# Routing inside the output projection, item 0 fetched ahead of the item table, keys and values ahead of the mLSTM transposes

### Which function is being tuned?

```python
mix = jnp.concatenate([a_out, m_out], axis=-1) @ w_out[l]
h = layer_norm(DN_ALPHA * h + mix, ln1_g[l], ln1_b[l])
ffn = moe(h, w_router[l], b_router[l], w_gu[l], b_gu[l], w_down[l], b_down[l])
h = layer_norm(DN_ALPHA * h + ffn, ln2_g[l], ln2_b[l])
# moe, cut:
logits = (xf @ w_router + b_router).astype(jnp.float32)
top_v, top_e = lax.top_k(logits, TOP_EXPERTS)
gates = jax.nn.softmax(top_v, axis=-1)
...
gu = xb @ w_gu[e] + b_gu[e]
h = (up + 1.0) * gate * jax.nn.sigmoid(SWIGLU_ALPHA * gate)
y = h @ w_down[e] + b_down[e]
```

### What was edited?

Five things are moved. (1) The key and value matmuls ("kt", "V") run ahead of the mLSTM transposes ("mt") instead of behind them, and both are copied out by VectorE. (2) The router's product gives logits with tokens on partitions, so the transposes "rtt" are gone; picks of a tile follow its logits inside the output projection, and counts and ranks are summed up tile by tile in an eighth PSUM bank; the gates are made in three groups of tiles (0 to 3, 4 to 6, 7). (3) Item 0's slots are marked from the ranks alone, without the table; its two blocks are fetched while the down-bias products of tiles 3 to 7 run, and the table is made behind these. (4) The sum alpha * h + down bias is made in place and stored from `h1all`, without staging buffers; the final LayerNorm's rows are loaded by SyncE's queue. (5) The weight slabs of item 0 are issued at other places in SyncE's order, their high parts are made ahead of the loop, and buffers move in SBUF to make this possible.

```diff
...
         ucT = at("ucT", X + 86, [P, 4, S])
         vaug = at("vaug", X + 102, [P, NT, 4, MD + 1])
         zs = at("zs", X + 118.5, [P, NT, 4, MD])
-        Vn = at("Vn", X + 102, [P, NT, AH * AD])
-        KTr = at("KTr", X + 118.5, [P, 4, S])
+        Vn = at("Vn", 32, [P, NT, AH * AD])
+        KTr = at("KTr", X + 86, [P, 4, S])
         sm = at("sm", X + 134.5, [P, NT, SMALL])
...
-            filled(sp, last_use[5])
-            half_slabs(0, a["w_gu"][0])
-
             filled(sp, ("L", NT * AH - 1, 1))
             copied(sp, ("L", NT * AH - 1, 1))
             for g in range(4):
                 sp.dma_start(h1all[:, 2 * g:2 * g + 2, :], a["x"][:, 2 * g:2 * g + 2, :]).then_inc(xres_in, 16)
             sp.wait_ge(o_full, NT)
+            half_slabs(0, a["w_gu"][0])
             sp.dma_start(bsrc[:, :], a["b_gu"]).then_inc(bias_all_in, 16)
-            for q in range(9, 11):
-                filled(sp, last_use[q - 3])
-                half_slabs(q - NPRE, a["w_gu"][q - NPRE])
             for t in range(NT):
+                if t == 5:
+                    sp.wait_ge(bias_rounded, 3)
+                    sp.dma_start(bias3, bpart[:, :, :].bitcast(f32)).then_inc(bias_out, 16)
+                if t == NT - 1:
+                    for q in range(9, 11):
+                        filled(sp, last_use[q - 3])
+                        half_slabs(q - NPRE, a["w_gu"][q - NPRE])
                 sp.wait_ge(h1_done, t + 1)
-                sp.dma_start(hext[t * P:(t + 1) * P, 0:D], h1all[:, t, :]).then_inc(h_out, 16)
-            sp.wait_ge(bias_rounded, 3)
-            sp.dma_start(bias3, bpart[:, :, :].bitcast(f32)).then_inc(bias_out, 16)
-            sp.wait_ge(gates_done, 1)
-            sp.dma_start(hext[:, D:HROW].rearrange("(t p) e -> p t e", p=P), gates[:, :, :]).then_inc(gate_out, 16)
-            for t in range(NT):
+                sp.dma_start(hext[t * P:(t + 1) * P, 0:D], h1all[:, t, :]).then_inc(h_out[t // (NT - 1)], 16)
+
+            def gates_stored(g):
+
+                lo, hi = GATES[g]
+                sp.wait_ge(gates_done, g + 1)
+                sp.dma_start(hext[lo * P:hi * P, D:HROW].rearrange("(t p) e -> p t e", p=P), gates[:, lo:hi, :])\
+                  .then_inc(gate_out, 16)
+
+            def acc_stored(t):
+
                 sp.wait_ge(acc_half, t + 1)
-                sp.dma_start(acc[t * P:(t + 1) * P, :], accst[:, t % 2, :]).then_inc(acc_out[t % 2], 16)
+                sp.dma_start(acc[t * P:(t + 1) * P, :], h1all[:, t, :]).then_inc(acc_out[t // 4], 16)
+
+            gates_stored(0)
+            acc_stored(0)
+            gates_stored(1)
+            gates_stored(2)
+            for t in range(1, NT):
+                acc_stored(t)
+            sp.dma_start(lnq_g[:, :], a["ln2_g"].partition_broadcast(P)).then_inc(lnq_in, 16)
+            sp.dma_start(lnq_b[:, :], a["ln2_b"].partition_broadcast(P)).then_inc(lnq_in, 16)
 
...
                         ins = pe.matmul(b[:, (h % 2) * 129:(h % 2) * 129 + 129], mqk[:, 2, h, :], mwv[:, h, :],
                                         start=True, stop=True)
                     closes(ins, ("U", c, q))
-            for c in range(NT):
-                b = opened(("mt", c))
-                pe.wait_ge(mout, c + 1)
-                for h in range(MH):
-                    ins = pe.transpose(b[:, h * P:(h + 1) * P], zs[:, c, h, :], ident)
-                closes(ins, ("mt", c))
-
             for j in range(2):
                 copied(pe, ("ct", j))
             for n in range(2):
...
             for t in range(NT):
                 b = opened(("V", t))
                 closes(pe.matmul(b[:, :], cT[:, t * P:(t + 1) * P], w_ukv[:, 1, :], start=True, stop=True), ("V", t))
+
+            for c in range(NT):
+                b = opened(("mt", c))
+                pe.wait_ge(mout, c + 1)
+                for h in range(MH):
+                    ins = pe.transpose(b[:, h * P:(h + 1) * P], zs[:, c, h, :], ident)
+                closes(ins, ("mt", c))
 
             def wide(h):
 
...
-            def mix(t):
-                for n in range(2):
-                    w = slab_ready(6 + n)
-                    b = opened(("mix", t, n))
-                    for k in range(KT):
-                        ins = pe.matmul(b[:, :], catT[:, k, t * P:(t + 1) * P], w[:, k, :],
-                                        start=k == 0, stop=k == KT - 1)
-                    closes(ins, ("mix", t, n))
+            def mix(t, n):
+                w = slab_ready(6 + n)
+                b = opened(("mix", t, n))
+                for k in range(KT):
+                    ins = pe.matmul(b[:, :], catT[:, k, t * P:(t + 1) * P], w[:, k, :], start=k == 0, stop=k == KT - 1)
+                closes(ins, ("mix", t, n))
...
-                    ins = pe.matmul(b[0:NE, 0:P], w_rt[:, k, :], h1T[:, t % 2, k, :], start=k == 0, stop=k == KT - 1)
+                    ins = pe.matmul(b[:, 0:NE], h1T[:, t % 2, k, :], w_rt[:, k, :], start=k == 0, stop=k == KT - 1)
                 closes(ins, ("rt", t))
...
+            def counted_in(t):
+                pe.wait_ge(picks_done, t + 1)
+                if t == 0:
+                    pe.matmul(ps[NB][:, 0:(NT + 1) * NE], cb[:, 0:P], cb[:, P:P + 1].to_broadcast([P, (NT + 1) * NE]),
+                              start=True, stop=False)
+                for u in range(t + 1, NT + 1):
+                    pe.matmul(ps[NB][:, u * NE:(u + 1) * NE], cb[:, 0:P], picks_b[:, t, :],
+                              start=False, stop=False)
+                pe.matmul(ps[NB][:, t * NE:(t + 1) * NE], cb[:, P:2 * P], picks_b[:, t, :],
+                          start=False, stop=t == NT - 1).then_inc(counted, 1)
+
+            def gates_turned(j):
+                pe.wait_ge(gates_done, 2 * j + 1)
+                b = opened(("gt", j))
+                for i in range(4):
+                    ins = pe.transpose(b[0:NE, i * P:(i + 1) * P], gates[:, 4 * j + i, :], ident)
+                closes(ins, ("gt", j))
+
+            def down_bias(t, n):
+                copied(pe, ("gt", t // 4))
+                b = opened(("bd", t, n))
+                closes(pe.matmul(b[:, :], GT[:, t * P:(t + 1) * P], bdown[:, n * 512:(n + 1) * 512],
+                                 start=True, stop=True), ("bd", t, n))
 
             for t in range(NT):
                 copied(pe, ("at", t))
                 copied(pe, ("mt", t))
             for t in range(NT):
-                mix(t)
+                mix(t, 0)
+                if t > 1:
+                    router(t - 2)
+                mix(t, 1)
                 if t:
                     h_turned(t - 1)
                 if t > 2:
-                    router_turned(t - 3)
-                if t > 1:
-                    router(t - 2)
+                    counted_in(t - 3)
+            gates_turned(0)
+            down_bias(0, 0)
+            router(NT - 2)
+            down_bias(0, 1)
+            counted_in(NT - 3)
             h_turned(NT - 1)
-            router_turned(NT - 3)
-            router(NT - 2)
+            counted_in(NT - 2)
             router(NT - 1)
-            router_turned(NT - 2)
-            router_turned(NT - 1)
-            b = opened(("cnt",))
-            pe.wait_ge(picks_done, 1)
-            pe.matmul(b[:, 0:256], cb[:, 0:P], picks_b[:, :, :].rearrange("p t e -> p (t e)"), start=True, stop=True)
-            closes(pe.matmul(b[:, 256:512], cb[:, P:2 * P], picks_b[:, :, :].rearrange("p t e -> p (t e)"),
-                             start=True, stop=True), ("cnt",))
+            for n in range(2):
+                down_bias(1, n)
+            counted_in(NT - 1)
+            for n in range(2):
+                down_bias(2, n)
+
+            def find_slots(item, fill):
+
+                pe.wait_ge(slots_done, item * NT + NT)
+                if fill > 1:
+                    pe.wait_ge(tr_free[0], fill - 1)
+                for b in range(2):
+                    for t in range(NT):
+                        ins = pe.matmul(ps[TR_BANK[0]][:, 4 * b:4 * b + 2], slots[:, t * CAP + b * P:t * CAP + (b + 1) * P],
+                                        cb[:, 2 * P + 2 * t:2 * P + 2 * t + 2], start=t == 0, stop=t == NT - 1)
+                ins.then_inc(tr_full[0], 1)
+
+            for b in TR_BANK:
+                pe.wait_ge(out_of[b], len([1 for v in PLACE.values() if v[0] == b]))
+            find_slots(0, 1)
+            for n in range(2):
+                down_bias(3, n)
+            gates_turned(1)
+            for t in range(4, NT):
+                for n in range(2):
+                    down_bias(t, n)
             b = opened(("items",))
...
+            pe.wait_ge(tokens_in, 1)
+            for pair in range(4):
+                turn(xg, (1, 0), pair, (2, 1, 3, 2)[pair], first=pair == 1)
...
-            for n in range(2):
-                for m in range(4):
-                    copy_out(("kt", m, n), KTr[:, m, n * 512:(n + 1) * 512], filled(act, ("kt", m, n))[:, :])
-
...
```

(291 more changed lines are left out.)

157 lines of the change are left out of this document (40 added, 117 removed).

### Where does the old version spend its time?

One profiled execution on the slowest core, in us unless ns is written; L12 is line 12 of the kernel. 1 busy time (PEld: TensorE's weight loads), 2 busy tenths in 40 slices (PEclk: granted clock), 3 DMA queues, 4 the chain that ended last, 5 costly groups with the idle time before them and its releaser, 6 DMA issues.

```text
span 2427.5 us, 35431 instructions
## 1 busy us (share of the span) xinstructions
PE 2275.2 (94%) x10580; PEld 1678.0 (69%) x10581; DVE 1716.3 (71%) x2864; ACT 1340.8 (55%) x1720; POOL 352.4 (15%) x224
## 2 busy tenths in 40 slices
PE   8999998789999589999999999999999999999992
PEld 3544447568655267888878887888787788888872
DVE  0386795445433666787987888887978978878797
ACT  0368624555321235565775667665756757656575
POOL 0000931200010001010210111110201201101020
PEclk9999999899999589999999999999999999999996
DMA  4100002000203266686996979877978978867785
GB/s 173 70 5 35 1 1 122 1 1 1 96 0 126 98 221 219 225 295 230 348 347 223 326 271 347 309 287 241 337 278 304 358 263 307 313 228 276 259 323 197
DMA packets 80492, 489.27 MB, mean 202 GB/s; under 512 B 12147, under 2 KB 13427, under 8 KB 29331
## 3 DMA queue, kind: packets, MB, share of 16 engines
q1 hardware_dynamic: 67024, 450.06, 50.3%
q0 software_dynamic: 11440, 34.10, 5.8%
q10 hardware_dynamic: 1974, 4.42, 0.6%
HBM read 462.31 MB, written 33.69 MB: 204 GB/s over the span
## 4 chain that ended last, share of the span: by engine, by line
PE 66%; DVE 15%; issue 11%; ACT 4%; DVEq 3%; DMA 1%; ACTq 0%; POOL 0%; POOLq 0%; SPq 0%
DVE wlo L1623 8%; PE ps L812 7%; PE ps L810 7%; PE ps L811 7%; PE ps L538 6%; PE ps L807 6%; PE ps L808 6%; PE ps L549 5%; PE ps L730 5%; PE ps L831 3%; PE ps L712 2%; DVEq L382 2%; PE ps L693 2%; ACT whi L1104 1%; PE ps L700 1%
## 5 line engine op out<-in xcount | busy, mean ns | idle before, releaser
L1623 DVE TENSOR_TENSOR wlo<-raw,whi 128x2048 fp32r<-128x2048 f32 x388 | 886.0, 2288 | 251.0 <-ACT whi L1104 210.3
L1104 ACT ACTIVATE whi<-raw 128x2048 fp32r<-128x2048 f32 x388 | 743.0, 1916 | 356.9 <-PE ps L812 332.0
L812 PE MATMUL ps<-whi,xlo 128*128 128x512 f32 x1024 | 399.6, 390 | 0.0
L811 PE MATMUL ps<-wlo,xhi 128*128 128x512 f32 x1024 | 399.5, 390 | 0.0
L810 PE MATMUL ps<-whi,xhi 128*128 128x512 f32 x1024 | 398.9, 390 | 0.0
L1824 POOL DMA_INDIRECT acc<-ysb,idx_cur x45 | 88.0, 1955 | 973.6 <-DVE ysb L1672 600.4
L812 PEld LDWEIGHTS ps<-whi,xlo 128*128 128x128 f32 x1024 | 192.3, 188 | 40.3
L811 PEld LDWEIGHTS ps<-wlo,xhi 128*128 128x128 f32 x1024 | 192.2, 188 | 40.2
L810 PEld LDWEIGHTS ps<-whi,xhi 128*128 128x128 f32 x1024 | 192.5, 188 | 39.1
L810 PE MATMUL ps<-whi,hhi 128*128 128x512 f32 x512 | 206.7, 404 | 0.0
L812 PE MATMUL ps<-whi,hlo 128*128 128x512 f32 x512 | 200.5, 392 | 0.0
(11 more groups left out here) (341 smaller groups left out, 3365.9 us busy)
## 6 DMA issues: line engine op xcount, KB each, us to landing
raw<-in_w_gu SPq DMA_DIRECT2D x260, 1024.0 KB, 6.5
raw<-in_w_dn SPq DMA_DIRECT2D x128, 1024.0 KB, 5.4
raw<-in_w_out SPq DMA_DIRECT2D x2, 2048.0 KB, 11.3
h1all<-in_x SPq DMA_DIRECT2D x4, 1024.0 KB, 8.6
hext<-h1all SPq DMA_DIRECT2D x8, 512.0 KB, 12.1
acc<-accst SPq DMA_DIRECT2D x8, 512.0 KB, 2.6
fin<-acc SPq DMA_DIRECT2D x4, 1024.0 KB, 8.1
out<-fin SPq DMA_DIRECT2D x8, 512.0 KB, 2.6
```

The lines of the kernel that those rows point to most:

```text
L811: pe.matmul(bank_ap, hi, wlo[:, slot, col, :], start=False, stop=False)
L812: return pe.matmul(bank_ap, lo, whi[:, slot, col, :], start=False, stop=stop)
L1104: act.activation(whi[:, j % 2, 4 * g:4 * g + 4, :], raw[:, (j + 2) % 3, 4 * g:4 * g + 4, :], ACT.Copy)\
L1623: dve.tensor_tensor(wlo[:, j % 2, s, :], raw[:, (j + 2) % 3, s, :], whi[:, j % 2, s, :].bitcast(f32), ALU.subtract).then_inc(lo_done, 1)
```

### What were the times without the change?

| | |
|---|---|
| time, median of 3 runs | 2430.12 us (2427.85 to 2432.9) |
| profiled execution: its time, its span | 2429.33 us, 2427.5 us |
| TensorE busy | 2275.2 us (94%) |
| VectorE busy | 1716.3 us (71%) |
| ScalarE busy | 1340.8 us (55%) |
| granted TensorE clock, 700 to 740 us / 800 to 860 us | 1.00 / 0.50 |
| one split of weights on VectorE (`wlo`, 128x2048) | 2288 ns, 388 of them |
| one copy of keys or values (128x512) on VectorE | 0.69 us |

### What did the forecast say?

The prediction took the chain to be bound where TensorE waits or does in-line work that could overlap: 10 us (keys and values) + 41 us (routing) = 51 us off 2430, 2379, taken as 2380 us; range 2369 to 2393.

### Did it help?

Run time went down by 1.8%.

The changed kernel takes 2389.19 us (median of 4 runs, 2384.79 to 2390.07) against 2430.16 us of the kernel before; the ratio is 0.9824 (95% interval 0.9812 to 0.9836), 41 us less. The forecast was 2380 us, range 2369 to 2393. The profiled execution took 2389.23 us, its span is 2387.4 us.

What follows compares the result with a forecast made beforehand.

Steps and rivals of the forecast that it cites:

- Keys and values: mLSTM normalisation: key and value matmuls, 14.3 us in the chain, run beside ScalarE's 12.4 us; estimated saving 10 us.
- the remainder behind the normalisation: After the mLSTM normalisation: VectorE's sixteen copies, then eight transposed blocks, some 6 us behind the last; not all 14.3 us saved.
- From the projection to item 0: Output projection's end to item 0's first matmul: 92.7 us before; index at 795, item 0 near 825, gain 41 us.
- The end of that stage: Behind the down-bias products, about 813: table, turns and first weight splits on VectorE; item 0 starts near 825.
- The fetch is outlasted by the products: Ahead of item 0: fetched rows land by about 807, ten remaining down-bias products last to about 813.
- The items do the same work: From item 0 on: the items' work is unchanged, so no term enters the 51 us sum.
- The way to a slower end: Moved buffers or new order delay each of 32 items by over 1.6 us, say 2: 2443 us; chance 0.02.

### Why was the prediction right, and what it sized wrongly?

The time fell by 41 us to 2389 us, inside the range of 2369 to 2393 and 9 us above the forecast of 2380. The main cause, 32 us, is that routing, the marking of item 0's slots and its fetch no longer stand in one line behind the output projection: item 0 starts 60.8 us behind it instead of 92.7. The second is that the products of keys and values run beside the mLSTM's normalisation: attention starts 3.2 us behind that instead of 17.9. Of the parts of the first that were undone alone, the largest is VectorE's routing, which now runs inside the projection: with the routing of tiles 0 to 5 moved behind the projection again, the way to item 0 grew by 15.8 us and the kernel by 12.8 us. Nearly all of the error of 9 us lies in the way to item 0, which was shortened by 9 us less than forecast. The smaller misses (about 2 us more from keys and values, 2 us lost at item 0, 3.5 us at the start of the mLSTM in the profile) partly cancel, and that is luck.

- **Keys and values: mechanism right, 10 us forecast, about 12 measured.** The forecast let the 14.3 us of products of keys and values run under ScalarE's normalisation of the mLSTM and held back some 4 us for copies on VectorE behind it. With their old order put back alone, the kernel took 2401.0 us, 11.8 more than the changed kernel. In the traces the way from normalisation to attention is 14.7 us shorter; 1.4 of that are lost in attention. The step that was off is the remainder behind the normalisation: VectorE had copied keys and values by 463.0 us, 2.3 us before it ended, and only the last mLSTM tile followed.
- **From the projection to item 0: 41 us forecast, 32 measured.** The forecast counted from the end of the projection. It put the index of item 0's tokens, which the fetch needs, 22 us behind the projection, let ten of sixteen down-bias products follow in 17.3 us and end at 40, and item 0 start at 52. Measured were 27.6 for the index, 46.7 for the end of the products, and 60.8. The step that failed is that the six products ahead of the index were put at nothing on the way to it: they take 11.5 us there. They are TensorE's work like the others: with two routers at 3.6 us each (granted clock 0.50; 1.7 us inside the projection, at 1.00) and the transposes, they fill TensorE. Putting the last tile's logits ahead of all down-bias products brought the index to 21.4 us, about the forecast's number, and the kernel still took 2388.3 us, because fourteen products then stood behind it. With all sixteen replaced by a product of one pass, which leaves the down bias out, the way from the projection to item 0 took 50.9 us, and the kernel 2377.7; VectorE's sums with the down bias then stand in the chain of waits. So TensorE's queue sets the start of item 0 in both orders that were tried, and a lighter queue lets it start sooner. The queue ran at the lower clock (0.50); what the higher one would save in it is not shown, as idle products put into two of TensorE's waits held the clock only up to a wait between them.
- **The end of that stage: 12 us forecast, 14.1 measured.** The table, loading it, two splits of weights and the turns of item 0's tokens took from 809.4 to 823.5 us.
- **The fetch is outlasted by the products: right.** The rows were there at 799.2 us, the products ended at 809.4. Held until the item table is made, the fetch cost 2.2 us on the way to item 0 (1.6 by the medians, within the spread of the runs). Of the 32 us, the early fetch itself thus brings about 2. From the sum behind the last product to item 0 it took 27.0 us in the kernel before, 14.1 in the changed one and 16.5 with the fetch held; so some 10 of these 13 us lie in what else left that stretch, above all the wait for the last store (2.8 us of VectorE) and the marking of item 0's slots (842.1 to 846 us). That is read from the traces: neither was tried alone.
- **The items do the same work: nearly.** From item 0 to the end the changed kernel takes 2.0 us more. The first quarter of item 0, to its second bias product, takes 12.4 us (823.51 to 835.90) against 10.2 (865.62 to 875.81). There the granted clock is 0.65 from 824 to 830 us, where the kernel before has 1.00 from 866 on.
- **The way to a slower end**, every item delayed by the moved buffers, is not seen: the 2.0 us are lost at the first item, not spread over all.

### What carries over to other kernels?

When work is taken off one engine's chain, add up what the other engine still has to do in that stretch, at the clock that the rows show for it, before counting the chain as shortened: here an index 6 us earlier brought nothing and rows landed 20 us earlier brought 2 us, while TensorE's queue stayed as long. A product placed "in a gap" is free only if its engine has that gap; moving it ahead of a step that it used to follow does not shorten the queue. And a transfer that ends ten microseconds before its data are used is a sign that it is not the bottleneck, which one added wait can confirm.

### What did the runs show of the hardware that I had not expected?

A TensorE that is busy all the time can stay at the lower clock. In the changed kernel, windows of the trace (stretch, its length, busy us of TensorE, its weight loads, VectorE, ScalarE and GpSimd, granted clock, DMA share, GB/s):

```profile
763.00:768.00 5.00, 1.12 (x15) 0.80 (x13) 3.12 (x7) 3.06 (x6) 0.00 (x0) 0.87 0.87 305
768.00:772.00 4.00, 4.00 (x12) 2.50 (x12) 1.01 (x2) 1.39 (x2) 0.00 (x0) 0.50 0.79 297
800.00:810.00 10.00, 10.00 (x16) 3.73 (x15) 4.00 (x6) 0.43 (x2) 0.00 (x0) 0.50 0.40 161
824.00:830.00 6.00, 6.00 (x19) 4.67 (x19) 4.78 (x11) 0.13 (x1) 0.00 (x0) 0.65 0.54 179
830.00:840.00 10.00, 10.00 (x60) 8.13 (x59) 6.16 (x7) 4.92 (x6) 0.00 (x0) 1.00 0.49 152
```

It fell to 0.50 (1.2 GHz) in a wait of TensorE of 3.9 us (764.1 to 767.9), stayed there from 800 to 810 us with TensorE busy in 10.00 of 10.00 us on down-bias products with 32 rows, and rose to 1.00 (2.4 GHz) only during item 0's products with 128 rows. The kernel before shows the same from 820 to 838 us: 18.00 of 18.00 us busy, clock 0.50. The Trainium skill (TensorE: Matmul & The Clock Gate, section "What's actually happening") names these two levels and says that activity releases the throttle; the levels agree with the rows, while in these stretches a busy engine was not released. No run varied the number of rows alone, so that the 32 rows are the reason is not shown.

The start of the mLSTM, where the code is the same in the changed kernel and all its edits, differed from one profile to the next: its normalisation began at 449.1 us in the run whose fetch waited for the table and at 452.9 in the changed kernel. It went with the clock: in these seven profiles the granted clock from 384 to 390 us was 1.00, 0.85, 0.85, 0.73, 0.68, 0.68 and 0.58, and the normalisation began at 449.1, 450.7, 450.7, 452.4, 452.8, 452.9 and 453.9 us. In the kernel before it was 1.00 and 449.4 us, so the +3.5 us at the start of the changed kernel's profile fit the clock there too. Differences of 2 to 4 us between profiles are therefore read here within a stage, not by the spans.
